# The last expert's output rows as plain transfers of single rows

**Profiler page.** One profiled execution on the slowest core, in us unless ns is written; L12 is line 12 of the kernel. 1 busy time (PEld: TensorE's weight loads), 2 busy tenths in 40 slices (PEclk: granted clock), 3 DMA queues, 4 the chain that ended last, 5 costly groups with the idle time before them and its releaser, 6 DMA issues.

```text
span 1965.7 us, 36679 instructions
## 1 busy us (share of the span) xinstructions
PE 1910.0 (97%) x16641; PEld 890.1 (45%) x16641; DVE 460.1 (23%) x814; ACT 297.9 (15%) x542; POOL 140.5 (7%) x214
## 2 busy tenths in 40 slices
PE   6999999999969999999999999999999999999997
PEld 3889787779852333333333333333333333333332
DVE  2442255556362101101110110101111110110114
ACT  4222244444220000000000000000000000000001
POOL 2000000000111101000010100101010010100004
PEclk9999999999979999999999999999999999999999
DMA  9751111112569999999999999999999999999996
GB/s 393 278 207 62 46 49 50 48 45 96 204 251 363 414 419 412 420 412 418 414 412 421 413 419 413 418 414 413 419 413 419 410 418 415 413 409 412 419 403 243
DMA packets 102164, 644.51 MB, mean 328 GB/s; under 512 B 11744, under 2 KB 15216, under 8 KB 44416
## 3 DMA queue, kind: packets, MB, share of 16 engines
q1 hardware_dynamic: 94544, 618.23, 76.9%
q0 software_dynamic: 6608, 20.85, 3.4%
q10 hardware_dynamic: 864, 3.15, 0.4%
HBM read 625.66 MB, written 16.52 MB: 327 GB/s over the span
## 4 chain that ended last, share of the span: by engine, by line
PE 94%; DMA 3%; DVE 2%; issue 0%; SPq 0%; ACT 0%; POOL 0%; POOLq 0%; DVEq 0%; ACTq 0%
PE ps L870 92%; DMA slab_x<-in_w_mod_blocks 1%; DMA gg_c<-gg_dram 1%; PE ps L1039 1%; DMA out<-fin 0%; DMA xe<-xn_dram,idx_g 0%; PE ps L958 0%; DVE topi L2006 0%; DVE topv L2005 0%; DVE work L2008 0%; PE ps L1176 0%; DVE Gs L1838 0%; PE ps L903 0%; PE ps L1069 0%; SPq L593 0%
## 5 line engine op out<-in xcount | busy, mean ns | idle before, releaser
L870 PE MATMUL ps<-ring,xeT 128*32 128x512 f32 (+1 forms) x9216 | 915.8, 558 | 0.6 <-DVE xeT L2061 0.6
L870 PEld LDWEIGHTS ps<-ring,xeT 128*32 128x32 f32 x9216 | 299.4, 110 | 610.7 <-issue 609.8
L870 PE MATMUL ps<-ring,hidT 128*32 128x512 f32 x4224 | 459.3, 592 | 1.0 <-DMA ring<-in_w_dn 1.0
L870 PEld LDWEIGHTS ps<-ring,hidT 128*32 128x32 f32 x4224 | 137.2, 110 | 313.8 <-issue 311.6
L2138 DVE TENSOR_TENSOR hid<-sil,ps 128x768 f32<-128x768 f32 (+1 forms) x48 | 42.6, 888 | 918.5 <-ACT sil L1640 918.5
L1640 ACT ACTIVATE sil<-ps 128x768 f32<-128x768 f32 (+1 forms) x48 | 36.3, 757 | 961.9 <-PE ps L870 961.9
L870 PE MATMUL ps<-hT_hi,gq_hi 128*128 128x320 f32 x256 | 88.2, 344 | 0.0
L870 PE MATMUL ps<-in_hi,hT_hi 128*128 128x384 f32 x240 | 82.2, 343 | 0.0
L870 PE MATMUL ps<-in_lo,hT_hi 128*128 128x384 f32 x240 | 80.4, 335 | 0.0
L870 PE MATMUL ps<-in_hi,hT_lo 128*128 128x384 f32 x240 | 80.3, 335 | 0.0
L870 PE MATMUL ps<-hT_hi,gq_lo 128*128 128x320 f32 x256 | 79.1, 309 | 0.0
(11 more groups left out here) (256 smaller groups left out, 1418.1 us busy)
## 6 DMA issues: line engine op xcount, KB each, us to landing
ring<-in_w_gu SPq DMA_DIRECT2D x256, 1024.0 KB, 24.5
ring<-in_w_dn SPq DMA_DIRECT2D x176, 1024.0 KB, 22.8
ring<-in_w_gu_rest SPq DMA_DIRECT2D x128, 768.0 KB, 23.0
slab_y<-in_w_mod_blocks SPq DMA_DIRECT2D x8, 2048.0 KB, 8.3
in_slab<-in_w_in_blocks SPq DMA_DIRECT2D x6, 1536.0 KB, 8.9
gq<-in_w_gates SPq DMA_DIRECT2D x16, 512.0 KB, 3.4
slab<-in_w_mod_blocks SPq DMA_DIRECT2D x3, 2048.0 KB, 16.4
x<-in_x_sample SPq DMA_DIRECT2D x8, 512.0 KB, 4.8
```

The lines of the kernel that those rows point to most:

```text
L870: return pe.matmul(out, lhsT, rhs, start=first, stop=last, **kw)
```

**Old kernel.**

- median of 3 runs: 1968.03 us (1966.82 to 1968.99)
- profiled execution, its own time: 1967.5 us
- its span: 1965.7 us
- TensorE busy: 1910.0 us (97%)
- VectorE busy: 460.1 us (23%)
- ScalarE busy: 297.9 us (15%)
- GpSimd busy: 140.5 us (7%)
- granted TensorE clock, mean: 0.99
- moved by DMA: 644.51 MB, mean 328 GB/s

**Task.**

```python
def expert_choice_ffn(h, w_router, w_gate, w_up, w_down):
    ...
    g, idx = lax.top_k(aff.T, cap)          # cap = 2*T/16: 64 latent, 16 context rows
    xe = xt[idx]
    hid = jax.nn.silu(jnp.einsum('ecd,edf->ecf', xe, w_gate)) * jnp.einsum('ecd,edf->ecf', xe, w_up)
    ye = jnp.einsum('ecf,efd->ecd', hid, w_down) * g[..., None].astype(h.dtype)
    out = jnp.zeros_like(xt).at[idx.reshape(-1)].add(ye.reshape(-1, D))
    return out.reshape(B, S, D)

def layer(...):
    ...
    y = expert_choice_ffn(h, w_router, w_gate, w_up, w_down)
    x = x + gt2 * rmsnorm(y, g_post_ffn)
```

**Change tried.** GpSimd's three indirect stores go. Instead SyncE and ScalarE read the places of the last expert's tokens out of `idxR` into registers, ahead of the end, and store each token's row with a plain DMA of its own: 2 x 512 elements from two partitions to one row of the output. SyncE stores the 16 context rows and latent rows 32 to 63, ScalarE latent rows 0 to 31. The semaphore `idx_ready` goes; its one wait is now on `tab_set`, which is set a few instructions later on VectorE.

```diff
+        ROWS_ACT = 32
+
+        def chosen(eng, j, low, high):
+            return eng.value_load(idxR[j:j + 1, E_ - 1:E_], min_val=low, max_val=high)
+
+        def whole_row(out, x):
+            return out[0, bass.ds(x, 1), :].rearrange("o (n d) -> (o n) d", n=2)
...
+            sp.wait_ge(tab_set, 1)
+            context = [chosen(sp, CL + j, LAT, TOK - 1) for j in range(CC)]
+            latent = [chosen(sp, j, 0, LAT - 1) for j in range(ROWS_ACT, CL)]
             for i, t in enumerate(LAST):
                 sp.wait_ge(f_ready, i + 1)
                 dst = y_prompt[0] if t == NL else y_sample[0, t * P:(t + 1) * P]
                 sp.dma_start(dst, fin[t][:, :]).then_inc(prompt_stored if t == NL else out_stored, 16)
+            sp.wait_ge(prompt_stored, 16)
+            sp.wait_ge(f_ready, NT + 1)
+            for j, x in enumerate(context):
+                sp.dma_start(whole_row(y_prompt, x - LAT), yrB[j:j + 33:32, :]).then_inc(out_rows, 16)
             sp.wait_ge(out_stored, 16 * NL)
-            sp.wait_ge(prompt_stored, 16)
-            sp.wait_ge(out_rows, 48)
+            sp.wait_ge(f_ready, NT + 2)
+            for j, x in enumerate(latent):
+                sp.dma_start(whole_row(y_sample, x), yrA[ROWS_ACT + j::CL, :]).then_inc(out_rows, 16)
+            sp.wait_ge(out_rows, 16 * (CC + CL - ROWS_ACT))
+            sp.wait_ge(act_rows, 16 * ROWS_ACT)
...
-            pool.wait_ge(idx_ready, 1)
+            pool.wait_ge(tab_set, 1)
...
-            latents = y_sample[0].rearrange("t (n d) -> (t n) d", n=2)
-            context = y_prompt[0].rearrange("t (n d) -> (t n) d", n=2)
             z_rstd(0, 1, 64)
-            pool.wait_ge(prompt_stored, 16)
-            pool.wait_ge(f_ready, NT + 1)
-            for n in range(2):
-                pool.indirect_dma_start(context, bass.IndirectOffsetOnAxis(ap=idx_oB[n][:, :], axis=0),
-                                        yrB[32 * n:32 * n + CC, :], None).then_inc(out_rows, 16)
             z_rstd(1, 0, P)
-            pool.wait_ge(out_stored, 16 * NL)
-            pool.wait_ge(f_ready, NT + 2)
-            pool.indirect_dma_start(latents, bass.IndirectOffsetOnAxis(ap=idx_sA[:, :], axis=0), yrA[:, :],
-                                    None).then_inc(out_rows, 16)
...
+            latent = [chosen(act, j, 0, LAT - 1) for j in range(ROWS_ACT)]
             last = (0, E_ - 1)
             result_out(before(last))
             silu(last, 0)
...
             act.activation(f_dump[:, 0:512], yrA[:, :], ACT.Square, scale=D ** -0.5, accum_out=ssz[:, 0:1]).then_inc(f_sq, 1)
+            act.wait_ge(out_stored, 16 * NL)
+            act.wait_ge(f_ready, NT + 2)
+            for j, x in enumerate(latent):
+                act.dma_start(whole_row(y_sample, x), yrA[j::CL, :]).then_inc(act_rows, 16)
```

More of the change, by code:

```diff
@@ L370, in program @@
         wr_ready, shift_done = sem("wr_ready"), sem("shift_done")
-        idx_ready = sem("idx_ready")
+        act_rows = sem("act_rows")
         w_used = sem("w_used")
@@ L2101, in _ @@
             dve.tensor_copy(idx_g[2][:, :], ps[:, 3, 2 * E_:2 * E_ + 1]).then_inc(idxg_set, 1)
-            dve.tensor_copy(idxT[:, 2, :], ps[:, 3, 2 * E_:3 * E_]).then_inc(idx_ready, 1)
+            dve.tensor_copy(idxT[:, 2, :], ps[:, 3, 2 * E_:3 * E_])
             dve.wait_ge(tabT_done, 3)
```

**After the run.**

| | before | changed |
|---|---|---|
| median | 1968.01 us (4 runs, 1966.82 to 1968.99) | 1992.9 us (4 runs, 1990.41 to 1993.88) |
| profiled execution, its own time | 1967.5 us | 1990.41 us |
| its span | 1965.7 us | 1988.6 us |
| VectorE starts on `yrA` from the last matmuls | 1952.47 us | 1952.36 us |
| from there to the end of the span | 13.2 us | 36.2 us |

A forecast was written before the change was run, and what follows sets the result against it. Bound by the tail after TensorE's last matmul: SyncE's issues at 0.33 us end at 1968.5, landing 2.5 us later at 1971.0, 5 us past the old 1965.7; predicted 1973 us, range 1962 to 1981.

The forecast's parts named there:

- A transfer of one row was taken to cost 0.33 us to issue: Tail on SyncE and ScalarE: estimated issue price per row, from one slab's; SyncE's 32 latent rows then take 10.6 us.
- the 2.8 us of the indirect store: Tail before the change: GpSimd's store lands 2.8 us after its issue at 1956.90; basis for the estimated 2.5 us landing.
- the forecast end of 1971.0 us: End of the changed kernel: SyncE's latent rows issued by 1968.5, the last landing 2.5 us later; 5 us past 1965.7.
- The strongest way to the other side: Tail issues at 0.10 us each: rows land by 1961.9, GpSimd's drain is short, about 1964 us; chance of faster 0.27.
- Up to 5.8 us: Program's end: most the change can win if GpSimd's 8.8 us drain, ending at 1965.5, is long because of its stores.
- Register loads: Idle stretches ahead of the tail: no cost at the end; at worst token tiles' stores are pushed back a little.
- SyncE's queue: Tail: SyncE issues 16 context then 32 latent rows until 1968.5; ScalarE, with 32 latent rows, ends earlier, at 1966.7.

**Why the prediction was wrong.**

The main cause: 48 stores of one row stand one behind the other on SyncE, each costing 0.72 us to issue, 34.7 us in all (1952.4 to 1987.1), where GpSimd had stored all latent rows with one issue of 1.05 us. With the same bytes in four plain transfers, to fixed rows of the outputs, the kernel took 1966.3 us in place of 1992.9. The direction was forecast (1973 us, slower, with a chance of 0.48), the size was not: 24.9 us slower in place of 5.

- *A transfer of one row was taken to cost 0.33 us to issue, the least that a slab of 128 partitions showed.* This is the step that failed. It cost 0.51 us, and 0.21 us stood between two of them, which the sum did not have (0.04 us with fixed places). The 16 context rows took 11.4 us in place of 5.3, the 32 latent rows 23.0 in place of 10.6. The last row landed 1.1 us behind the end of its issue in place of 2.5: the 2.8 us of the indirect store, on which the 2.5 leaned, had been counted from the issue's start. From the forecast end of 1971.0 us these make 1971.0 + 6.1 + 12.4 - 1.4 = 1988.1, and the last row had landed at 1988.2. The profile before had shown 0.33 us for a slab and 0.50 us from one of four token tiles to the next on this queue; the forecast took the lower of the two for a kind of transfer that it had not seen. Even 0.50 us would have put the end at 1979.1 only (1952.6 + 48 x 0.50 + 2.5); the rest is the work between two issues.
- *Where the 0.51 us, and the 0.72 us of a step, come from.* Little of the issue is the address in a register, more of the step: with fixed places an issue while the other queue was idle took 0.47 us and a step 0.52, against 0.51 and about 0.71. The kernel gained only 3.4 us behind the last matmuls by it (32.8 us in place of 36.2), because its issues stretched while both queues were busy. Their price went from 0.47 to 0.68 us where they followed one another without register work, and with ScalarE's rows left out it did not. With 16 half rows from neighbouring partitions in each transfer in place of two, an issue took 0.42 us. The Trainium skill says in "DMA: Bandwidth & Descriptors", section "Why a DMA increments its semaphore by 16 and not by 1", that a transfer uses as many DMA engines as the largest number up to 16 that divides the slowest dimension of both its sides, and that the issuing sequencer itself writes the rest of the semaphore's 16. A transfer of two half rows would leave 14 to the sequencer and one of 16 none. That the second was the cheaper to issue (0.42 against 0.47 us alone, against 0.68 with both queues busy) agrees with it; no run here measured that write by itself, and the two kinds of transfer also differ in where their partitions lie.
- *The strongest way to the other side was that an issue of two descriptors is far cheaper than one of 128, 0.10 us.* It is not: two half rows took 0.47 us, 16 took 0.35 to 0.44, and 64 took 0.52 in one issue, while the token tiles of 128 partitions had taken 0.33 us each in the kernel before. The price does not rise with the descriptors.
- *Up to 5.8 us were said to be there if GpSimd's drain is long because of the stores just ahead of it.* It is not because of them. Without any store of GpSimd near the end the drain still took 7.9 us, against 8.8, and started 2.2 us sooner. In all eight traces it ends 7.3 to 7.5 us behind the end of GpSimd's last instruction, be that a store or a small arithmetic one. With four plain transfers for the rows the end fell to that drain, and the stretch from VectorE's start on `yrA` out of the last matmuls to the end was 10.3 us against 13.2. So the prize was 2.9 us, half of the 5.8. What the drain waits for was not tried.
- *Register loads were said to cost nothing at the end, and to push back the token tiles' stores a little at worst.* The first is right, the second fell short: 48 loads on SyncE took 27 us and pushed the first tile store back by 13 us (14.5 with the loads alone). Yet with the loads alone the kernel took 1969.4 us against 1968.7 (ratio 1.0003, 0.9993 to 1.0013). ScalarE's 32 loads ended at 1865.9, only 0.2 us ahead of its next piece of work. The Trainium skill gives about 0.6 us as the floor of such a load ("DMA: Bandwidth & Descriptors", section "Latency and other measured facts"); the whole step here was 0.57 us, near it, but the load instruction alone took 0.27 us, well under it, and the measurement decides.
- *SyncE's queue was named as the one that ends last, with ScalarE sooner.* Right: ScalarE was through at 1980.4, SyncE at 1987.1. With the context rows back on GpSimd both started together, and the kernel took 1986.1 us: the context rows ahead of SyncE's latent ones explain 7 us of the loss and no more.

One thing stays open. The median moved by 24.9 us and the two traces differ by 22.9. The profiled execution was the fastest of four of the changed kernel, and what the other three did 2.2 to 3.5 us longer no trace shows.

**What to carry to other kernels.**

Count the issues that stand in a row behind the last result, and price each with the step from one start to the next, register work included: here 0.72 us, so that 48 of them were 35 us, while an indirect store of all rows was one issue of 1.05 us. What counts is how many fit in until the old end. An estimate from these numbers: a queue could start on the latent rows at 1956.1, and its last issue has to be over 1.5 us ahead of the end (1987.1 against 1988.6), so about 11 rows on a queue would have ended the span where it ended before ((1965.7 - 1.5 - 1956.1) / 0.72), and about 7 would have kept the 2.9 us that could be won; SyncE had 48 rows and ScalarE 32. Before a store is moved off an engine to shorten its drain, see whether the drain shrinks without it: here the end came 2.9 us sooner, and the drain was still 7.9 us long.

**What the runs showed of the hardware.**

- The issue of a plain store does not grow with what it carries, and two half rows are dearer than 16: 0.47 us (4 KB from 2 partitions), 0.42 us (32 KB from 16), each with a fixed address and with the other queue idle; 0.52 and 0.57 us for two of 128 KB from 64 partitions, issued side by side; 0.33 us for the token tiles of 512 KB from 128 partitions.
- SyncE and ScalarE stretch one another's issues when both issue transfers of two partitions without a gap: 0.47 us became 0.68, a step 0.73 on each. With 16 partitions they did not (0.42 and 0.44 us side by side). The Trainium skill says in "Perfetto Trace Analysis", section "DMA Instruction — HWDGE (DVE, Sync)", that the generator of descriptors is locked for one sequencer at a time, and that the shown time of an issue holds the wait for this lock and the sequencer's own increments of the semaphore. The stretching would fit the lock, which no run tested; the 16-partition issues, two of 0.42 and 0.44 us side by side in steps of 0.46 and 0.47 us, show that the lock cannot cover a whole issue.
- GpSimd's drain took 7.9 us although its last DMA lay 20 us back, and 8.8 us where a store was still to run when it began; SyncE's took 7 ns. Counted from the end of GpSimd's last instruction, the drain ended 7.3 us later in the five kernels without an indirect store near the end and 7.5 us later in the three with one.
